# Latent pooling in two parts, with z kept in DRAM between them

## The chip, the core and the metric

The kernel runs on one NeuronCore of a Trainium2 chip (trn2). The time is device microseconds from the program's start to its end. The engines are PE (TensorE), DVE (VectorE), ACT (ScalarE), POOL (GpSimd) and SP (SyncE), each with an instruction stream of its own that is worked off in order; they wait for one another by semaphores. Transfers are issued by SP, ACT and POOL and run on the core's 16 DMA engines.

## The reference, cut to what matters

One layer of a backbone is computed for 256 context tokens (a sequence) and 1024 latent tokens (a grid of 16 rows of 64). All is float32, the width is 1024. For each of the two streams:

```python
h = rmsnorm(x) * (1 + sc1) + sh1                # adaLN
u, v, zb, q, k, rv, rg_f, rg_b, gm = split(h @ w_in)
y_a = gelu(u) * (mix128 @ layernorm(gelu(v)))   # per chunk of 128 tokens
y_b = pool(zb)                                  # below
y_c = silu(rg_f)*norm(ret_f) + silu(rg_b)*norm(ret_b)   # retention, both directions
merged = sig(ga)*y_a + sig(gb)*y_b + sig(gc)*y_c
x = x + gt1 * (merged @ w_out)
h2 = rmsnorm(x) * (1 + sc2) + sh2
x = x + gt2 * peer(h2)                          # 8 heads x 16 experts of 16384 for each token
```

`pool`: the channels of z are in four groups of 256, with windows of 2, 4, 8 and 16. For the latents, `mean` is the sum over a window x window box of the grid around each token, over the count of tokens in it; the result of a group is `(mean - z) @ pool_w[group] * pool_scale`. So a latent token needs z of tokens in other chunks: with the window of 16 an output chunk reads between 5 and 8 of the 8 chunks.

`peer`: each token picks 128 experts (8 heads, 16 each, out of 16384) by product keys. Each expert has a row of `peer_u` (dotted with h2) and one of `peer_v` (summed with softmax x gelu of the dot).

## The kernel before, in words

**Chunks, groups, sections.** The 1280 tokens are 10 chunks of 128 (0 and 1 context, 2 to 9 latent). The work before the experts (the "front") goes by stage and group. Stage 0 computes retention and pooling of the context, stage 1 those of all 8 latent chunks together. Then each group of chunks, `GROUPS = ((0, 1), (2, 3), (4, 5, 6), (7, 8, 9))`, has v and u, the gates, the merge, the output projection, h2 (`Plan.group`, L305), and then its queries and rankings (`queries`, `ranking`). The order in `make_front` (L455): stage 0, group 0, queries 0, stage 1, then for groups 1, 2, 3 the group and its queries.

**The experts.** For each chunk 128 "rows" R are worked off, 1280 in all. A row gathers for 128 token and expert pairs one expert each with an indirect DMA of POOL (L1044: 128 partitions x 2048 floats, u and v together), into one of 6 and later 8 slots. DVE computes the dots with h2 (L1619), ACT gelu and weight (L1085, L1088), and PE sums the weighted v rows in PSUM (L1343), with a matrix made by ACT (L1096). Of the rows 80 to 223 every 16 are "chained": DVE multiplies and adds them (L1631), and PE does one matmul pair with a constant matrix for the 16.

**The order of the work.** `Plan.merge` (L495) puts rows and front into one list of events, and every engine walks that list. The front from the first ranked heads of one group to those of the next is a section; the rows of the earlier group are spread evenly over it, by the largest of the costs (PE, ACT, DVE) that each event carries. Section A runs from group 0's first ranking to group 1's; it holds rows 0 to 255, and its costs sum to 1077.9. In these costs stage 1's z begins at 490.2 and group 1 at 711.0, group 1's queries at 969.3. Section B has rows 256 to 511 and a sum of 733.0; group 2 begins in it at 64.4 and its queries at 501.8. In the third and fourth section lie rows 512 to 895 and the rest.

**Weights.** `ring` has two buffers of 2 MB. SP loads unit u+1 when it comes to the first event of unit u, and after PE has done the last tile of unit u-1 (`load_unit`, L830; the call is at L868). SP works in order: a store or a load that waits holds up all behind it. The units of the part at hand: wz 0, the pooling matrices of windows 2 and 4 (`mlat` 0, 8 blocks of 128x128, 512 KB), wz 1, `mlat` 1 (windows 8 and 16, 25 blocks, 1600 KB), then group 1's first (`wa` 0).

**z and pooling (L275 to L303 of `stage`).** For each half j of the channels (512): eight z tiles (PE 8 matmuls of 128x512 each, ACT copies them to `zb[1]`, arena columns 0 to 4095). Then the box sums, "pm": PE multiplies z (transposed by the product) with the 128x128 blocks of the box matrix, `pool_block(g, o, s)` for output chunk o and source chunk s. There are 15, 22, 34 and 52 blocks for the four windows, each for two halves of the group's 256 channels, so 246 matmuls; a matmul has two records in the trace. A step is one window and four output chunks, with two pm tiles of 512 columns; ACT copies each to `tmp` (three buffers). "pw" multiplies with `pool_w` (L1478), two tiles a step; DVE scales them by the counts and `pool_scale` into `inb` 0 or 1 (L1838), and SP stores them to `pool_scratch` (L925), from where the group's `gb` tiles read them later. pw's scaling waits until the store of two tiles before has landed. `pool_scale` lies in `inb` 2 and 3, `pool_w` (one half) behind column 13824 of the arena.

**Around it.** `gin` (L927) loads a group's normalized input from DRAM, `gln` (L938) the layer norm's weights `lng` and, for groups 0 and 1, the subkeys. For groups 2 and 3 both stand at the end of the group before, ahead of its queries on SP. The rankings that remain at the end of a group's queries ("topb", "topc", DVE; 3.0 each in the plan) fill the next group's v, gate and rg tiles, one a tile (`fill`).

Of the kernel before, what the change touches and what calls it, by code (L numbers as in the profile page):

```python
# [14 lines left out]
P = 128  # L15
# [40 lines left out]
FIRST = (0, 1)  # L56

# [110 lines left out]
class Plan:  # L168
# [56 lines left out]
    def stage(self, G_):  # L225
# [50 lines left out]
        for j in range(2):  # L276
            for i in range(nch):
                ev = self.add("z", 1, ("wz", j, G_), g=G_, i=i, j=j, pe=7.0, act=.6)
                self.at["z", G_, j, i] = ev.t
            if G_ and j:  # L280
                self.add("gin", g=1)
            todo = [(g, half) for g in (2 * j, 2 * j + 1) for half in range(2 if G_ else 1)]
            for n, (g, half) in enumerate(todo):
                unit = ("mlat", j) if G_ else ("mctx",)
                for b in range(2 if G_ else 1):
                    ev = self.add("pm", 1, unit, g=G_, i=g, j=half, h=b, z=step + n,
                                  pe=5.0 if G_ else 2.0, act=.6)
                    self.at["pm", G_, step + n, b] = ev.t
                    if n and b == 0:
                        self.pool_weights(G_, step + n - 1, todo[n - 1])  # L290
            self.pool_weights(G_, step + len(todo) - 1, todo[-1])
            step += len(todo)
# [6 lines left out]
    def pool_weights(self, G_, step, what):  # L299
        n = 2 if G_ else 1  # L300
        ev = self.add("pw", n, g=G_, i=what[0], j=what[1], z=step, y=self.pools, pe=1.8 * n, dve=.7 * n)
        self.pools += n
        self.at["pw", G_, step] = ev.t + n - 1  # L303

    def group(self, k):  # L305
# [77 lines left out]
        if 1 <= k < len(GROUPS) - 1:  # L383
            self.add("gin", g=k + 1)
            self.add("gln", g=k + 1)
# [69 lines left out]
    def make_front(self):  # L455
# [185 lines left out]
def build(nc, a):  # L641
    plan = Plan()
    units, last, at, ins = plan.units, plan.last, plan.at, plan.ins
    with ExitStack() as ctx:
# [32 lines left out]
        pw = view(13 * D + UW, D, "p (g b n) -> p g b n", g=2, b=2)  # L677
# [83 lines left out]
        def bank(t):  # L761
# [4 lines left out]
        yd = nc.dram_tensor("pool_scratch", [NC, P, D], F32, kind="Internal").ap()  # L766
        x1d = nc.dram_tensor("x1_scratch", [NC, P, D], F32, kind="Internal").ap()
# [6 lines left out]
            m8_out m8_in mod_done pk_done modd_out lng_in subk_in psc_in pw_in hT_out hg_in state_in state_out  # L774
# [50 lines left out]
        last_rank = at["rank", 0, 4 * len(GROUPS[0]) - 1]  # L825
        block = ctx.enter_context(nc.Block())

        @block.sync
        def _(sp):
# [36 lines left out]
            for ev in plan.events:  # L866
# [41 lines left out]
                elif k == "z" and ev.i == 0:  # L908
                    if ev.j == 0:
                        for b in (2, 3):  # L910
                            sp.wait_ge(o_out[b], 32 * scans_by(ev.g) // INS)
                        sp.dma_start(psc, a["psc"]).then_inc(s["psc_in"], 16)
                        if ev.g:
                            filled(sp, last_rank)
                    else:
                        filled(sp, at["pw", ev.g, 3 if ev.g else 1])
                    sp.dma_start(pw.rearrange("p g b n -> p (g b n)"), a["poolw"][:, ev.j * D:(ev.j + 1) * D]
                                 ).then_inc(s["pw_in"], 16)
                elif k == "pw":
                    for n in range(ev.n):  # L920
                        b = (ev.y + n) % 2
                        emptied(sp, ev.t + n)
                        for c2 in range(2):
                            c = c2 if ev.g == 0 else CC + 4 * ev.j + 2 * n + c2
                            sp.dma_start(yd[c][:, ev.i * GW:(ev.i + 1) * GW], inb[:, b, c2 * GW:(c2 + 1) * GW]  # L925
                                         ).then_inc(pool_out[b], 16)
# [11 lines left out]
                elif k == "gln":  # L938
                    g = ev.g
                    if g < 2:  # L940
                        filled(sp, at["pw", FIRST[g], 7 if FIRST[g] else 3])
# [9 lines left out]
                elif k == "ln1":  # L951
                    g = ev.g
                    if g < 2:
                        G_ = FIRST[g]
                        emptied(sp, at["pw", G_, 7 if G_ else 3])
                        for b in range(2):
                            sp.wait_ge(pool_out[b], 32 * (2 + 8 * g))
                        for b in range(INS):
                            sp.wait_ge(o_out[b], 32 * scans_by(G_) // INS)
# [90 lines left out]
        def _(eng):  # L1050
# [77 lines left out]
            for ev in plan.events:  # L1128
# [114 lines left out]
                elif k == "z":  # L1243
                    filled(eng, t)
                    if ev.j == 0 and ev.i == 0:
                        eng.wait_ge(s["sm_done"], scans_by(ev.g))
                    A_(zb[ev.g][:, ev.i, :], bank(t), ACT.Copy).then_inc(freed[t % BANKS], 1)
                elif k == "pm":
                    filled(eng, t)
                    n = 2 * ev.z + ev.h if ev.g else ev.z  # L1250
                    if n >= TMPS:
                        filled(eng, at["pw", ev.g, (n - TMPS) // (1 + ev.g)])
                    A_(tmp[:, n % TMPS, :], bank(t), ACT.Copy).then_inc(freed[t % BANKS], 1)
# [8 lines left out]
                elif k == "u":  # L1262
                    filled(eng, t)
                    if ev.g and ev.j == 0 and ev.i == 0:
                        eng.wait_ge(s["h2_done"], BASE[ev.g])
                    A_(A[:, ev.i, ev.j * UW:(ev.j + 1) * UW], bank(t),
                       ACT.Gelu_apprx_tanh).then_inc(freed[t % BANKS], 1)
                elif k in ("ga", "gc", "gb"):
                    filled(eng, t)
                    if k == "ga" and ev.i == 0 and ev.j == 0 and ev.g:  # L1270
                        for c in GROUPS[ev.g - 1]:
                            eng.wait_ge(h2_out[c], 16)
                    if ev.x >= TMPS:
# [44 lines left out]
        def _(pe):  # L1318
# [30 lines left out]
            for ev in plan.events:  # L1349
# [105 lines left out]
                elif k == "pm":  # L1455
                    for i in range(len(STAGES[ev.g])):
                        emptied(pe, at["z", ev.g, ev.i // 2, i])
                    ch = ev.i % 2 * GW
                    room(t)
                    if ev.g:  # L1460
                        ch += ev.h * P
                        blocks = pool_blocks(ev.i // 2)
                        for n in range(LCH // 2):
                            o = ev.j * LCH // 2 + n
                            here = [(c, pool_block(ev.i, o, c)) for c in range(LCH)]
                            done = group(bank(t)[:, n * P:(n + 1) * P],
                                         [(zb[1][:, c, ch:ch + P],
                                           ring[:, ev.u % 2, blocks.index(b) * P:(blocks.index(b) + 1) * P])
                                          for c, b in here if b])
                        done.then_inc(full[t % BANKS], 1)  # L1470
                    else:
                        wc = ring[:, ev.u % 2, 0:2 * D].rearrange("p (g s t) -> p g s t", g=G, s=CC)
                        for b in range(2):
                            done = group(bank(t)[:, b * CTX:(b + 1) * CTX],
                                         [(zb[0][:, c, ch + b * P:ch + (b + 1) * P], wc[:, ev.i, c, :])
                                          for c in range(CC)])
                        done.then_inc(full[t % BANKS], 1)
                elif k == "pw":  # L1478
                    pe.wait_ge(s["pw_in"], 16 * (before(ev.g, 2, 2) + ev.i // 2 + 1))
                    for b in range(1 + ev.g):  # L1480
                        emptied(pe, at["pm", ev.g, ev.z, b])
                    for n in range(ev.n):
                        room(t + n)
                        for c2 in range(2):
                            pairs = []
                            for b in range(2):
                                if ev.g:
                                    src = tmp[:, (2 * ev.z + b) % TMPS, (2 * n + c2) * P:(2 * n + c2 + 1) * P]
                                else:
                                    src = tmp[:, ev.z % TMPS, b * CTX + c2 * P:b * CTX + (c2 + 1) * P]  # L1490
                                pairs.append((src, pw[:, ev.i % 2, b, :]))
                            done = group(bank(t + n)[:, c2 * GW:(c2 + 1) * GW], pairs)
                        done.then_inc(full[(t + n) % BANKS], 1)
# [80 lines left out]
        def _(dve):  # L1574
# [133 lines left out]
            for ev in plan.events:  # L1708
# [110 lines left out]
                elif k == "pw":  # L1819
                    if ev.z == 0:  # L1820
                        dve.wait_ge(s["psc_in"], 16 * (before(ev.g, 1, 1) + 1))
                        for b in range(2):
                            dve.wait_ge(o_out[b], 32 * scans_by(ev.g) // INS)
                    scale = psc[:, ev.i * GW:(ev.i + 1) * GW].unsqueeze(1).to_broadcast([P, 2, GW])
                    for n in range(ev.n):
                        y = ev.y + n
                        filled(dve, t + n)
                        if y >= 2:
                            dve.wait_ge(pool_out[y % 2], 32 * (y // 2))
                        if ev.g == 0:  # L1830
                            v.tensor_tensor(inb[:, y % 2, :].rearrange("p (c d) -> p c d", c=2),
# [201 lines left out]
```

## Time and profile before

| | |
|---|---|
| median of 3 runs | 4669.1 us (4667.02 to 4670.47) |
| span of the profiled execution, first to last instruction | 4668.9 us |
| PE / DVE / ACT / POOL busy | 81% / 60% / 35% / 35% of the span |
| granted clock of PE, mean | 0.855 |
| DMA | 1672.72 MB, 358 GB/s; the expert gathers (queue 0) 1342.26 MB |
| POOL's wait before gathers | 2988.3 us, most of it for PE's row matmuls (1826.6) |

The profile's page shows 40 equal slices of the span. PE's busy share is 9 tenths in most slices of the first half and falls to 6 in the last quarter; the DMA share rises from 5 and 6 to 9. The first gather starts at 518 us. PE's busy share can hide waits, as the ends of matmuls are modelled; the timeline shows the gaps. The granted clock 1.0 is 2.4 GHz, 0.5 is 1.2 GHz.

### The profile page before, as it was taken

What the parts mean: (1) busy time and instruction counts of PE and PEld (TensorE: products, weight loads), DVE (VectorE), ACT (ScalarE), POOL (GpSimd) and SP (SyncE); (2) the same over time, 40 slices, a digit from 0 to 9 for tenths busy, and PEclk for the clock granted to TensorE, in tenths of its full rate; (3) what the DMA queues carried; (4) which work ended last, traced back from release to release, by engine and by line L of the source; (5) the groups of instructions that cost most, each with busy time, mean ns of one, the idle gap of its engine ahead of it and who ended that gap; (6) DMA issues with size and microseconds to landing.
All of it is one profiled execution on the core that took longest, in us unless ns stands there. A gap on an engine that the chain in (4) does not pass through costs nothing. (4 is left out here: it accounts for less than half of the span.)

```text
span 4668.9 us, 44491 instructions
## 1 busy us (share of the span) xinstructions
PE 3795.0 (81%) x12065; PEld 1585.2 (34%) x12065; DVE 2791.6 (60%) x6341; ACT 1638.7 (35%) x5132; POOL 1624.3 (35%) x1312
## 2 busy tenths in 40 slices
PE   6899899898998779999785897888777556666666
PEld 4645455565644323353321231333222111111110
DVE  1112577566676685654699656544578994544444
ACT  4210344332112243432344433323434453333333
POOL 0000033222222233333343434444344445555554
PEclk8999999999999879999886997999777666666666
DMA  6655688888999889999999999999999999999998
GB/s 258 227 189 185 230 320 318 296 297 329 361 385 390 337 322 403 388 381 381 383 392 355 401 394 364 418 385 402 415 391 396 386 403 405 415 421 415 415 421 353
DMA packets 289467, 1672.72 MB, mean 358 GB/s; under 512 B 29312, under 2 KB 71360, under 8 KB 111424
## 3 DMA queue, kind: packets, MB, share of 16 engines
q0 software_dynamic: 184320, 1342.26, 71.9%
q1 hardware_dynamic: 96736, 304.18, 17.3%
q10 hardware_dynamic: 8160, 23.43, 1.5%
q8 instruction: 97, 1.59, 0.1%
q14 instruction: 154, 1.26, 0.1%
HBM read 1631.98 MB, written 37.78 MB: 358 GB/s over the span
## 5 line engine op out<-in xcount | busy, mean ns | idle before, releaser
L1044 POOL DMA_INDIRECT slots<-in_peer,idxR x1280 | 1618.0, 1264 | 2988.3 <-PE ps L1343 1826.6
L1343 PE MATMUL ps<-slots,lhs 128*64 128x512 f32 x4544 | 1507.7, 778 | 681.6 <-ACT lhs L1096 678.5
L1619 DVE CUSTOM_DVE_ANT_0 slots<-slots,h2R 128x1024 f32<-128x1024 f32 x1280 | 1546.4, 1224 | 764.7 <-issue 688.3
L1327 PE MATMUL ps<-ring,arena 128*128 128x512 f32 (+2 forms) x4300 | 1563.0, 521 | 40.4 <-DMA ring<-in_wq 20.9
L1327 PEld LDWEIGHTS ps<-ring,arena 128*128 128x128 f32 x4300 | 788.9, 196 | 839.6 <-issue 777.9
L1343 PEld LDWEIGHTS ps<-slots,lhs 128*64 128x64 f32 x4544 | 298.0, 160 | 1789.4 <-ACT lhs L1096 1560.5
L1085 ACT ACTIVATE gelus<-dots 128x1 f32<-128x1 f32 x1280 | 256.2, 200 | 1490.7 <-DVE dots L1619 1486.7
L1096 ACT ACTIVATE lhs<-fold,wgts 128x64 f32<-128x64 f32 x1136 | 395.2, 348 | 37.1
L1088 ACT ACTIVATE wgts<-gelus,gsmR 128x1 f32<-128x1 f32 x1280 | 377.1, 295 | 42.4 <-ACT gelus L1085 0.3
L1327 PE MATMUL ps<-ring,slots 128*128 128x512 f32 (+1 forms) x704 | 250.8, 518 | 0.3 <-DMA ring<-in_wz 0.3
L1631 DVE SCALAR_TENSOR_TENSOR slots<-slots,wgts 128x1024 f32<-128x1024 f32 x135 | 173.1, 1282 | 74.6 <-ACT wgts L1088 69.0
L1327 PEld LDWEIGHTS ps<-ring,slots 128*128 128x128 f32 x704 | 134.1, 191 | 114.1 <-issue 106.1
L1275 ACT ACTIVATE tmp<-ps 128x512 f32<-128x512 f32 x60 | 35.8, 597 | 286.7 <-PE ps L1327 286.7
L1327 PE MATMUL ps<-arena,ring 128*128 128x512 f32 x256 | 115.2, 605 | 8.1 <-DMA arena<-hT_scratch 8.1
L1887 DVE SCALAR_TENSOR_TENSOR tmp<-tmp,ps 128x512 f32<-128x512 f32 x40 | 27.5, 688 | 154.6 <-ACT tmp L1280 154.6
L1619 DVE DVE_READ_ACCUMULATOR2_ANT dots<- 128x1 f32 x1280 | 106.0, 83 | 0.0
L1117 ACT ACTIVATE gsmR<-es,rsum 64x8 f32<-64x8 f32 x320 | 95.0, 297 | 8.1 <-DVE rsum L1706 0.9
L1299 ACT ACTIVATE arena<-ps 128x512 f32<-128x512 f32 x40 | 23.8, 595 | 195.9 <-PE ps L1327 195.8
L1280 ACT ACTIVATE tmp<-ps 128x512 f32<-128x512 f32 x40 | 23.9, 597 | 189.3 <-PE ps L1327 189.3
L1085 ACT ACT_TABLE_LOAD x59 | 75.7, 1283 | 22.4 <-DVE dots L1619 21.5
L1442 PE MATMUL ps<-arena,tmp 128*128 128x256 f32 x160 | 53.2, 415 | 36.4 <-DVEq L1811 18.3
L1805 DVE SCALAR_TENSOR_TENSOR arena<-arena,gch,ps 128x256 f32<-128x256 f32 x80 | 34.9, 478 | 68.8 <-PE ps L1448 66.1
(196 smaller groups left out, 2293.4 us busy)
## 6 DMA issues: line engine op xcount, KB each, us to landing
ring<-in_whead SPq DMA_DIRECT2D x24, 2048.0 KB, 11.4
ring<-in_wa SPq DMA_DIRECT2D x24, 2048.0 KB, 11.2
ring<-in_wq SPq DMA_DIRECT2D x16, 2048.0 KB, 17.4
slots<-in_peer,idxR POOLq DMA_INDIRECT x1280, 12.4
ring<-in_wlate SPq DMA_DIRECT2D x16, 1024.0 KB, 6.9
ring<-in_wgc SPq DMA_DIRECT2D x16, 1024.0 KB, 10.0
ring<-in_wgb SPq DMA_DIRECT2D x8, 2048.0 KB, 11.6
ring<-in_wout SPq DMA_DIRECT2D x8, 2048.0 KB, 11.3
```

The source lines that it names most:

```text
L1044: g.indirect_dma_start(out=slot(R), out_offset=None, in_=a["peer"], in_offset=bass.IndirectOffsetOnAxis(ap=idxR[:, p % KEEP, g2, col:col + ...
L1085: st.link(A_(gelus[:, n:n + 1], dots[:, n:n + 1], ACT.Gelu_apprx_tanh))
L1088: weights = A_(wgts[:, n:n + 1], gelus[:, n:n + 1], ACT.Copy, scale=gsmR[:, p % KEEP, g2, col:col + 1])
L1096: A_(lhs[:, n, :], fold[:, :], ACT.Copy, scale=wgts[:, n:n + 1]).then_inc(s["w_done"], 1)
L1117: done = A_(gsmR[i * HALF:(i + 1) * HALF, p % KEEP, g2, h * 8:h * 8 + 8], es[there, z % 2, hd, :].rearrange("p (q i) -> p i q", i=2)[:, i, :],
L1275: A_(tmp[:, ev.x % TMPS, :], bank(t), ACT.Tanh, scale=0.5).then_inc(freed[t % BANKS], 1)
L1327: done = mm(out, lhsT, rhs, start=n == 0, stop=n == len(pairs) - 1)
L1343: done = mm(ps[j * HALF:(j + 1) * HALF, g2, :], weights, slot(R)[:, D + j * UW:D + (j + 1) * UW], start=start, stop=stop)
L1442: mm(out, sm[:, ev.i % 2, r * P:(r + 1) * P], vv[ev.g][:, cs[r], :], start=True, stop=False)
L1619: v.tensor_tensor_reduce(out=u, in0=u, in1=h2R[:, g2, :], scale=1.0, scalar=0.0, op0=ALU.mult, op1=ALU.add, accum_out=dots[:, R % LHS:R % ...
L1631: v.scalar_tensor_tensor(out=here, in0=here, scalar=wgts[:, n:n + 1], in1=slot(R - 1)[:, D:2 * D], op0=ALU.mult, op1=ALU.add).then_inc(s[" ...
L1805: st.step(v.scalar_tensor_tensor(out=S[:, r, 1 - b, :], in0=S[:, r, b, :], scalar=gch[:, n:n + 1], in1=bank(t + 1)[:, r * DV:(r + 1) * DV] ...
```

## The change

Stage 1 keeps z and does pooling only for output chunks 0 and 1 of the latents (pair 0, group 1's). z, 2 MB for each channel half, is stored to DRAM. The pairs 1, 2 and 3 (chunks 2 to 7 of the latents, groups 2 and 3) are pooled behind group 1's queries and ahead of group 2 (`rest`): z is loaded back into the same place, half by half, `mlat`, `pool_w` (now at column 10240) and `pool_scale` are loaded again. A step is now one window and one pair: one pm tile with both channel halves, one pw tile. Each pm tile of the second part takes one part of the ranking (`fill(1)`). The layer norm's weights of group 2 are loaded after the pooling. The number of matmuls, scalings and stores of pooling stays as it was.

```diff
+PAIRS = ((0,), (0,), (1, 2, 3))
+POOLED = 2
...
+    def pooling(self, phase, j, step):
+        todo = [(g, q) for g in (2 * j, 2 * j + 1) for q in PAIRS[phase]]
+        for n, (g, q) in enumerate(todo):
+            ev = self.add("pm", 1, ("mlat", j) if phase else ("mctx",), g=phase, i=g, j=q, z=step + n,
+                          pe=5.0 if phase else 2.0, act=.6)
+            self.at["pm", phase, step + n] = ev.t
+            if n:
+                self.pool_weights(phase, step + n - 1, todo[n - 1])
+            if phase == POOLED:
+                self.fill(1)
+        self.pool_weights(phase, step + len(todo) - 1, todo[-1])
+        return step + len(todo)
+
+    def rest(self):
+        step = 0
+        for j in range(2):
+            self.add("zl", j=j)
+            step = self.pooling(POOLED, j, step)
...
+        ev = self.add("pw", 1, g=phase, i=what[0], j=what[1], z=step, y=self.pools, pe=1.8, dve=.7)
...
             self.add("gin", g=k + 1)
-            self.add("gln", g=k + 1)
+            if k + 1 != POOLED:
+                self.add("gln", g=k + 1)
...
         for k in range(1, len(GROUPS)):
+            if k == POOLED:
+                self.rest()
+                self.add("gln", g=k)
             self.group(k)
...
+                    if ev.g and ev.i == LCH - 1:
+                        emptied(sp, ev.t)
+                        sp.dma_start(zd[ev.j], zb[1].rearrange("p c d -> p (c d)")).then_inc(s["z_out"], 16)
+                elif k == "zl":
                     if ev.j == 0:
+                        sp.wait_ge(s["z_out"], 32)
+                        sp.wait_ge(s["h2_done"], BASE[POOLED])
+                        for c in GROUPS[POOLED - 1]:
+                            sp.wait_ge(h2_out[c], 16)
+                            filled(sp, at["h2c", c])
+                    else:
+                        filled(sp, at["pm", POOLED, last_pool[POOLED] // 2])
+                    sp.dma_start(zb[1].rearrange("p c d -> p (c d)"), zd[ev.j]).then_inc(s["zl_in"], 16)
+                    if ev.j == 0:
+                        sp.wait_ge(s["in_free"], takes_by[POOLED])
                         sp.dma_start(psc, a["psc"]).then_inc(s["psc_in"], 16)
+                        filled(sp, at["rank", POOLED - 1, 4 * len(GROUPS[POOLED - 1]) - 1])
                     else:
+                        filled(sp, at["pw", POOLED, last_pool[POOLED] // 2])
+                    sp.dma_start(pw[POOLED].rearrange("p g b n -> p (g b n)"), a["poolw"][:, ev.j * D:(ev.j + 1) * D]
                                  ).then_inc(s["pw_in"], 16)
...
                 elif k == "gln":
                     g = ev.g
+                    if g <= POOLED:
+                        filled(sp, at["pw", g, last_pool[g]])
+                    if g == 1:
+                        sp.wait_ge(s["z_out"], 32)
...
                 # ACT, event "z"
+                    if ev.g and ev.j and ev.i == 0:
+                        eng.wait_ge(s["z_out"], 16)
                     A_(zb[ev.g][:, ev.i, :], bank(t), ACT.Copy).then_inc(freed[t % BANKS], 1)
...
                 # PE, event "pm"
+                    if ev.g == POOLED:
+                        pe.wait_ge(s["zl_in"], 16 * (ev.i // 2 + 1))
```

## Rows read from the trace of the kernel before

**Rows 1.** Sections: us; busy PE, PEld, DVE, ACT, POOL; PEclk, DMA share, GB/s.

```profile
518.00:1610.00 1092.00, 984.61 (x3607) 566.86 (x3605) 749.02 (x1608) 347.35 (x1099) 295.44 (x256) 0.96 0.88 333
1610.00:2476.00 866.00, 757.00 (x2336) 302.77 (x2332) 592.97 (x1526) 333.95 (x1027) 318.36 (x256) 0.92 0.96 378
...
3650.00:4669.00 1019.00, 662.98 (x1568) 109.52 (x1566) 594.84 (x1191) 390.26 (x1314) 522.57 (x384) 0.65 0.99 405
```

**Rows 2.** The tile idxR: the expert gathers of POOL.

```profile
L1044 POOL DMA_INDIRECT slots<-in_peer,idxR x1280: 932/1064/2032, 518.3 to 4642.6; - x183
```

**Rows 3.** The page: queue 0, and the rows' dot on VectorE.

```profile
q0 software_dynamic: 184320, 1342.26, 71.9%
...
L1619 DVE CUSTOM_DVE_ANT_0 slots<-slots,h2R 128x1024 f32<-128x1024 f32 x1280 | 1546.4, 1224 | 764.7 <-issue 688.3
```

**Rows 4.** Stages, the same columns as rows 1.

```profile
518.00:1019.00 501.00, 454.10 (x1794) 279.00 (x1793) 354.61 (x944) 210.57 (x686) 136.50 (x120) 0.97 0.83 300
1019.00:1234.00 215.00, 200.46 (x894) 130.85 (x893) 144.37 (x205) 49.09 (x153) 62.71 (x53) 0.98 0.88 330
1234.00:1610.00 376.00, 330.05 (x922) 157.01 (x921) 250.03 (x461) 87.69 (x260) 96.22 (x84) 0.94 0.96 380
1610.00:1700.00 90.00, 54.23 (x148) 15.97 (x144) 84.17 (x284) 37.13 (x110) 27.18 (x25) 0.65 0.88 325
...
1750.00:2260.00 510.00, 485.30 (x1491) 203.98 (x1490) 287.36 (x553) 186.87 (x568) 184.99 (x146) 0.98 0.98 389
2260.00:2476.00 216.00, 171.25 (x574) 66.03 (x572) 182.38 (x586) 86.28 (x274) 86.87 (x72) 0.88 0.97 390
```

**Rows 5.** Waits from 1019 to 1234 us (z and pooling): total, times, longest.

```profile
POOL slots L1044 <- DVE slots L1631: 142.4, 50, 11.2
...
DVE inb L1838 <- DMA pool_scratch<-inb: 17.0, 5, 4.7
```

**Rows 6.** Waits from 1750 to 2260 us (group 2).

```profile
POOL slots L1044 <- PE ps L1343: 284.3, 68, 8.4
```

**Rows 7.** Timeline of PE from 2000 us: start, us, what.

```profile
2011.61 1.94 PE L1343 MATMUL ps<-slots,lhs 128*64 128x512 f32 x8
2013.48 7.13 PE L1327 MATMUL ps<-ring,arena 128*128 128x512 f32 x16
```

**Rows 8.** Groups by shape, PE, 1019 to 1234 us: busy, mean; idle before.

```profile
L1327 PE MATMUL ps<-ring,arena 128*128 128x512 f32 x256 | 110.5, 592 | 0.0
L1327 PE MATMUL ps<-ring,arena 128*128 128x128 f32 x492 | 56.7, 276 | 1.8 <-ACT arena L1247 1.8
L1327 PE MATMUL ps<-arena,tmp 128*128 128x256 f32 x127 | 31.2, 402 | 12.8 <-ACT tmp L1253 12.8
```

**Rows 9.** Timeline of PE from 1095 us, behind its longest wait.

```profile
1116.77 5.84 PE L1327 MATMUL ps<-arena,tmp 128*128 128x256 f32 x16 [10.94 <-ACT tmp L1253]
```

**Rows 10.** Timeline of SP from 1060 us: start, time to issue, what.

```profile
1075.28 0.33 SPq L855 DMA_DIRECT2D ring<-in_wz  x1
...
1180.21 4.13 SPq L855 DMA_DIRECT2D ring<-in_wa  x1
```

**Rows 11.** DMA issues from 1019 to 1234 us: KB each, us to landing.

```profile
ring<-in_wz SPq DMA_DIRECT2D x1, 2048.0 KB, 14.1
ring<-in_wa SPq DMA_DIRECT2D x1, 2048.0 KB, 16.6
```

**Rows 12.** The tile in_wz: landing of the four loads of z's weights.

```profile
DMA to landing us min/median/max: 8.2/11.8/17.0
```

**Rows 13.** DMA issues of the whole span: the store of the masks.

```profile
mask_scratch<-slots ACTq DMA_DIRECT2D x1, 1024.0 KB, 4.4
```

**Rows 14.** Timeline of SP from 1505 us: inputs, issued ahead of a unit.

```profile
1506.53 5.32 SPq L937 DMA_DIRECT2D arena<-hT_scratch  x3
```

**Rows 15.** Timeline of PE from 1515 us: the unit's first tile.

```profile
1537.12 8.16 PE L1327 MATMUL ps<-ring,arena 128*128 128x512 f32 x14 [11.29 <-DMA ring<-in_wq]
```

**Rows 16.** Columns as rows 1, 1111 to 1121 us: granted clock 0.50.

```profile
1111.00:1121.00 10.00, 4.23 (x10) 3.45 (x11) 10.00 (x15) 2.77 (x10) 4.05 (x4) 0.50 0.86 309
```

More of the change, by code:

```diff
@@ L281, in stage @@
                 self.add("gin", g=1)
[L282 to L292, printed above, removed]
+            step = self.pooling(G_, j, step)
+    def pooling(self, phase, j, step):
[15 more added lines that the diff above has]
+            step = self.pooling(POOLED, j, step)
     def fill(self, n=2):
@@ L825, in build @@
         last_rank = at["rank", 0, 4 * len(GROUPS[0]) - 1]
+        last_pool = [2 * 2 * len(pairs) - 1 for pairs in PAIRS]
+        pools_by = [sum(4 * len(pairs) for pairs in PAIRS[:phase + 1]) for phase in range(len(PAIRS))]
+        takes_by = [min(e for e, (what, c, _) in enumerate(ins) if c in GROUPS[g]) for g in range(len(GROUPS))]
         block = ctx.enter_context(nc.Block())
@@ L1249, in _ @@
                     filled(eng, t)
[L1250 to L1253, printed above, removed]
+                    if ev.g == POOLED and ev.z == 0:
+                        eng.wait_ge(s["tmp_free"], 10 * BASE[POOLED])
+                        for c in GROUPS[POOLED - 1]:
+                            eng.wait_ge(h2_out[c], 16)
+                    if ev.z >= TMPS:
+                        filled(eng, at["pw", ev.g, ev.z - TMPS])
+                    A_(tmp[:, ev.z % TMPS, :], bank(t), ACT.Copy).then_inc(freed[t % BANKS], 1)
                 elif k == "v":
@@ L1455, in _ @@
                 elif k == "pm":
-                    for i in range(len(STAGES[ev.g])):
-                        emptied(pe, at["z", ev.g, ev.i // 2, i])
-                    ch = ev.i % 2 * GW
-                    room(t)
[L1460 to L1473, printed above, removed]
+                    if ev.g == POOLED:
+                        pe.wait_ge(s["zl_in"], 16 * (ev.i // 2 + 1))
+                    else:
+                        for i in range(len(STAGES[ev.g])):
+                            emptied(pe, at["z", ev.g, ev.i // 2, i])
@@ new lines, in _ @@
+                    room(t)
+                    for b in range(2):
+                        ch = ev.i % 2 * GW + b * P
+                        if ev.g:
+                            blocks = pool_blocks(ev.i // 2)
+                            for n in range(2):
+                                here = [(c, pool_block(ev.i, 2 * ev.j + n, c)) for c in range(LCH)]
+                                done = group(bank(t)[:, (2 * b + n) * P:(2 * b + n + 1) * P],
+                                             [(zb[1][:, c, ch:ch + P],
+                                               ring[:, ev.u % 2, blocks.index(m) * P:(blocks.index(m) + 1) * P])
+                                              for c, m in here if m])
+                        else:
+                            wc = ring[:, ev.u % 2, 0:2 * D].rearrange("p (g s t) -> p g s t", g=G, s=CC)
@@ L1480, in _ @@
[L1480 to L1493, printed above, removed]
+                    pe.wait_ge(s["pw_in"], 16 * (2 * ev.g + ev.i // 2 + 1))
@@ L1494, in _ @@
+                    emptied(pe, at["pm", ev.g, ev.z])
+                    room(t)
+                    for c2 in range(2):
+                        done = group(bank(t)[:, c2 * GW:(c2 + 1) * GW],
+                                     [(tmp[:, ev.z % TMPS, b * CTX + c2 * P:b * CTX + (c2 + 1) * P],
+                                       pw[ev.g][:, ev.i % 2, b, :]) for b in range(2)])
+                    done.then_inc(full[t % BANKS], 1)
                 elif k in ("v", "u", "ga", "rg", "gb"):
@@ L1820, in _ @@
                     if ev.z == 0:
[L1821 to L1831, printed above, removed]
[L1832 to L1834 removed]
+                        dve.wait_ge(s["psc_in"], 16 * (ev.g + 1))
```

90 lines of the change are left out of this document (52 added, 38 removed).

## The prediction, made before the changed kernel had run

> **What bounds the kernel now.** The stages come first [rows 1]. The first expert gather starts at 518 us, the last at 4643 us [rows 2], and each of the 1280 moves 1342 / 1280 = 1.05 MB [rows 3]. In the last section, where little else runs, 384 gathers take 1019 us, some 2.6 us each, with the DMA at 0.99: there the gathers are the bound. Between rows 0 and 256 (section A) one takes 1092 / 256 = 4.27 us, between 256 and 512 (section B) 3.38 us. The change takes work from A and gives it to B, so the question is what each of the two waits for.
>
> In A's stretch of z and pooling, 1019 to 1234 us, PE is busy 200 of 215 us and the DMA 0.88 [rows 4]. The gathers wait there for VectorE's sums (142 us) [rows 5], and those are held back by the order of the program: PE is the bound. In the rest of A (group 1, two chunks for each 2 MB of weights, and its first queries) PE has 88% and the DMA 0.96: near both.
>
> B has three parts [rows 4]. From 1610 to 1700 VectorE is the bound (84 of 90 us, ranking). From 1750 to 2260, group 2, PE has 485 of 510 us and the DMA 0.98. Which one is it? POOL waits 284 us for PE's row matmuls [rows 6], and PE's timeline runs without a gap, 7.13 us of a tile, then two rows in 1.9 us, 0.93 a row [rows 7]. So PE is the bound there too. From 2260 to 2476 the DMA has 0.97, VectorE 182 and PE 171 of 216 us: mixed.
>
> **The change, part by part.** The plan spreads 256 rows over each section by its own costs (A 1077.9, B 733.0); the moved tiles carry 12 x 5.0 + 12 x 1.8 = 81.6.
>
> *Taken from A.* The box sums are 246 matmuls (492 records, 56.7 us, 0.115 each [rows 8]). Those of output chunks 0 and 1 stay: 3 + 5 + 7 + 11 = 26 blocks for two channel halves, 52 matmuls. 194 leave: 388 x 0.115 = 44.7 us. Of the pooling weights (31.2 us) three quarters leave, 23.5 us. PE's waits in this stretch, 12.8 us in three, one of 10.9 [rows 8, 9], go too: VectorE stood behind the stores of the two output buffers (17 us) [rows 5], and four tiles of output queue little. What stays is z 110.5, box sums 12.0, weights 7.8, chain ends 3, four waits of 0.9, less 2 of overlap: 135 us.
>
> *What loses its cover.* Pooling hid the next weights: the second z unit was issued at 1075.3 and had 47 us of pooling ahead of it, group 1's first unit, at 1180.2, had 54 [rows 10]. Now two steps stand behind z's first half: 32 x 0.115 + 16 x 0.246 + 1.7 of short waits = 9.3 us. SP issues the 2 MB store of z ahead of the 2 MB load. The load alone took 14.1 us here [rows 11] (8.2 to 17.0 for all four of its kind [rows 12]), a 1 MB store 4.4 [rows 13]. I take 20 us for both: PE waits 11. Behind the second half stand 13.9 us of work, and on SP the store, 1 MB of normalized input and the 2 MB unit: 26 us (16.6 for the unit behind the input [rows 11], and the store), so 12. Bounds: below, no wait; above, by the stretch where 1.5 MB of input, 0.5 MB and a 2 MB unit were issued from 1506.5 and PE had the unit at 1537.1 [rows 14, 15], 30.6 us for 4 MB: 21 and 24. After PE's wait of 10.9 us the weights' 16 matmuls took 5.84 us, where 16 x 0.246 is 3.9 [rows 9], with the granted clock at 0.50, that is 1.2 GHz [rows 16]: 3 us more for each wait. Together 29 (0 to 55). ScalarE also waits for the first store before it overwrites z; that store is ahead of the unit for which PE waits anyway, and PE has only chain ends to do for rows there: nothing more.
> From z to group 1: 135 + 29 = 164 us where there were 214: **-50**.
>
> *Rows moved within A.* The rows get 8% denser in what is left. Heads: from 116.4 to 126.0 rows, +9.5, chained on VectorE (355 of 501 us busy): +3 (0 to 9). Group 1 and queries: 87.1 to 94.3, +7.1, between nothing and 4.27 us each; 1.5, as PE and DMA are both nearly full: +11 (0 to 30). The layer norm's 0.5 MB leave SP's queue ahead of the query unit for which PE waited 11.3 us [rows 15]: -3 (-11 to 0). **A: -50 + 3 + 11 - 3 = -39** (-90 to +15).
>
> *Added to B.* Twelve steps. First half: box sums 13.4 us (58 matmuls), weights 11.8, 12.8 rows x 0.93: PE 37. VectorE: 12.8 rows x 1.3 (1.22 for the dot [rows 3] and the read of its sum), 12 scalings of 0.5, and six parts of ranking that now fill these steps, 3.0 each in the plan: 41. Second half: 136 matmuls 31.4, 11.8, 11.9: PE 55. 96 us. The first half's input (z, constants, weights) lands behind the ranking's stage. The second's doesn't: SP must store the last tile, so VectorE must have scaled it, before it loads 2 MB over the buffer, while PE, its rows too, stands. 12 us (8.2 to 17.0 [rows 12]), 1 for SP, 3 of slow clock: 16 (8 to 25).
> 25.6 rows are done within these steps and leave the others: 2.3 from the ranking at 1.3, 15.3 from group 2 at 0.93, 8 from the queries at 2 (0.93 to 2.6): -33 (-24 to -66). **B: 96 + 16 - 33 = +79** (+38 to +97).
>
> The later sections keep rows and work. ScalarE's 12 copies go with PE's. The new DMA is 4.2 MB out and 4.2 back for z, 2.2 of pooling constants, 1.0 of pooling weights, 0.5 of scales, 12 MB: 30 us at the last section's 405 GB/s if nothing had room; A's z stretch has 0.12 of its time. I count it in the waits alone.
>
> **Sum:** -39 + 79 = +40. The profiled execution spans 4668.9 us, the median is 4669.1. **4709 us.** In short: PE bounds both sections, so what moves is worth nothing, and three waits for 2 MB are new where one of 10.9 us goes. About 0.2% (9 us) is what can be told from no change.
>
> The Trainium skill, page "DMA: Bandwidth & Descriptors", section "Anatomy of one DMA — SWDGE (gpsimd) path", gives a DMA about 2.0 us and its bytes over 436 GB/s, 6.8 us for 2 MB; no load of z's weights here was under 8.2 [rows 12]. By it the sum would be some 20 us less, an estimate of 4689.
>
> **The rivals.**
> *1. B is bound by the gathers; faster.* Place: group 2 and its queries, DMA 0.98 and 0.97. Then PE's new tiles and wait cost nothing, and B grows by its new bytes: z 4.2, constants 2.2, weights and scales 1.5, 7.9 MB at B's 378 GB/s [rows 1] = 21 us. -39 + 21 = -18: **4651**. It decides once B grows by less than 39. For it: 389 GB/s in group 2 against 405 at the end. Against it: what POOL waits for and the timeline without gaps [rows 6, 7]. The Trainium skill, page "Perfetto Trace Analysis", section "Identifying the Most-Contended Engine", says that a kernel whose busiest engine changes may gain from interleaving its regimes; PE at 0.95 in group 2 agrees only in part. Chance 0.21.
> *2. The loads land early.* The gathers stop while PE waits and leave the DMA to SP: no waits in A (-79 + 3 + 11 - 3 = -68), 8 us in B (+71): **4672**, no change. For it: the landing of 8.2. Against: 14.1 in this stretch. Chance 0.14.
> *3. SP's queue is as crowded as at 1506 us.* Waits of 55 us in A, its 7 rows at 3 us, no gain from the layer norm's weights: -79 + 55 + 3 + 21 = 0; B 96 + 25 - 33 = +88: **4757**. For it: group 1 asks 2 MB for each 14 us. Chance 0.17.
> That nothing moves isn't a case: each engine's order is written out by the program.
>
> **How the numbers follow.** Forecast 0.43, rivals 0.21, 0.14, 0.17; 0.05 is left, 0.03 of it faster. Faster 0.21 + 0.03 = 0.24; same 0.14; slower 0.43 + 0.17 + 0.02 = 0.62. The forecast alone has 4685 to 4735. 8 in 10 reach over rival 1 and to the edge of rival 3: **4645 to 4755**.
>
> **What the profile after would show.** Gather 256 (counted from 0) at 1571 us for 1610 now, gather 512 at 2516 for 2476. From z to group 1 some 164 us, with two waits of PE near 11 us for weights. A stretch of pooling of some 112 us behind group 1's queries, with one wait for z's load. Group 2 with 15 fewer gathers and PE as full. It is wrong if gather 512 is before 2476 (rival 1), if no wait for weights shows (rival 2), or if gather 256 isn't earlier (rival 3).

## The result and the profile after

The changed kernel takes 4696.05 us (median of 4 runs, 4689.84 to 4701.55), the kernel before 4668.85: a ratio of 1.0061, interval 1.0048 to 1.0074, so 27 us slower. The forecast was +40, 4709 us.

The starts of the gathers, read off POOL's timeline of the one profiled execution, say where. Gather 256 starts at 1568.5 us (before 1610.5), gather 512 at 2495.0 (2476.5), gather 896 at 3674.0 (3649.9). A is 37 us shorter (forecast -39), B is 60.5 longer (+79), the third section 5.6 longer (0), and from gather 896 to the last the length is the same within 1 us. The first gather starts 5 us earlier.

PE's timeline after, from z to group 1 (start, length, what; in brackets the wait before it and what ended it):

```profile
1030.48 20.76 PE L1380 MATMUL ps<-ring,arena 128*128 128x512 f32 x48
...
1091.32 3.62 PE L1380 MATMUL ps<-arena,tmp 128*128 128x256 f32 x16
1105.82 15.89 PE L1380 MATMUL ps<-ring,arena 128*128 128x512 f32 x32 [10.88 <-DMA ring<-in_wz]
...
1165.00 8.28 PE L1380 MATMUL ps<-ring,arena 128*128 128x128 f32 x72 [0.88 <-ACT arena L1292]
1173.11 3.62 PE L1380 MATMUL ps<-arena,tmp 128*128 128x256 f32 x16
1193.92 9.35 PE L1380 MATMUL ps<-ring,arena 128*128 128x512 f32 x16 [17.18 <-DMA ring<-in_wa]
```

Pooling has shrunk to two short pieces, and behind each PE stands, 10.9 and 17.2 us, for a weight unit. The stretch takes 163.4 us from the first z tile to group 1 (1030.5 to 1193.9). Behind the second wait 16 records took 9.35 us where 7.13 is usual [rows 7], behind the first 32 took 15.89 us. The DMA engines were not idle while PE stood: in the 14.8 us up to the end of the first wait they had a share of 1.00, and POOL issued five gathers (columns as rows 1).

```profile
1091.00:1105.80 14.80, 3.93 (x21) 3.18 (x19) 10.32 (x16) 1.59 (x5) 4.80 (x5) 0.78 1.00 418
```

On SP's timeline the stores stand ahead of the loads:

```profile
1087.44 0.33 SPq L942 DMA_DIRECT2D z_scratch<-arena  x1
1087.82 0.43 SPq L875 DMA_DIRECT2D ring<-in_wz  x1
...
1164.77 0.33 SPq L942 DMA_DIRECT2D z_scratch<-arena  x1
1165.14 3.40 SPq L978 DMA_DIRECT2D arena<-hT_scratch  x2
1168.59 15.01 SPq L875 DMA_DIRECT2D ring<-in_wa  x1
```

The same in the list of DMA issues, 1030 to 1200 us (KB each, us to landing): the load of z's weights takes 18.0 us, 14.1 before [rows 11].

```profile
z_scratch<-arena SPq DMA_DIRECT2D x2, 2048.0 KB, 11.3
ring<-in_wa SPq DMA_DIRECT2D x2, 2048.0 KB, 20.7
ring<-in_wz SPq DMA_DIRECT2D x1, 2048.0 KB, 18.0
```

Section B by stage behind the ranking, columns as rows 1:

```profile
1660.00:1792.00 132.00, 109.65 (x632) 74.33 (x631) 90.69 (x229) 54.34 (x169) 40.45 (x37) 0.90 0.90 345
1792.00:2277.00 485.00, 472.95 (x1444) 202.22 (x1440) 243.98 (x442) 160.86 (x487) 166.89 (x126) 0.99 0.95 371
2277.00:2495.00 218.00, 183.43 (x602) 72.98 (x601) 178.79 (x572) 83.93 (x268) 80.26 (x70) 0.91 0.98 389
```

The first line is the new pooling: 132 us with 37 gathers. Its one long wait stands in the middle, for z's second half. The view names no releaser, but SP issued that load at 1714.70 us and it took 13.6 us to land, which is 1728.3, when PE goes on. PE, SP and the list of DMA issues from 1640 to 1800 us:

```profile
1708.31 2.00 PE L1380 MATMUL ps<-arena,tmp 128*128 128x256 f32 x8
1728.36 7.53 PE L1380 MATMUL ps<-ring,arena 128*128 128x128 f32 x40 [18.06 <-issue]
...
1677.50 37.15 SPq L966 DMA_DIRECT2D pool_scratch<-inb  x12
1714.70 0.44 SPq L952 DMA_DIRECT2D arena<-z_scratch  x1
...
arena<-z_scratch SPq DMA_DIRECT2D x1, 2048.0 KB, 13.6
```

PE's work in this stretch by shape: the box sums with the wait ahead of them, and the rows with their waits for ScalarE's matrices.

```profile
L1380 PE MATMUL ps<-ring,arena 128*128 128x128 f32 x388 | 51.3, 296 | 18.1 <-issue 18.1
L1396 PE MATMUL ps<-slots,lhs 128*64 128x512 f32 x148 | 38.3, 623 | 4.3 <-ACT lhs L1139 4.3
```

Group 2 has 485 us and 126 gathers. In the kernel before the same stretch, from its first tile to its first query, has 534 us and 153. The queries behind it had 238 us and 77 gathers and now have 218 and 70:

```profile
1704.00:2238.00 534.00, 507.65 (x1551) 211.63 (x1550) 314.27 (x628) 202.47 (x616) 195.93 (x153) 0.97 0.96 382
2238.00:2476.00 238.00, 193.25 (x636) 74.88 (x634) 190.75 (x600) 91.73 (x293) 93.68 (x77) 0.89 0.97 390
```

### The profile page after: what moved, and what is told of

Same layout as the page of the kernel before. It is cut to its first block and busy times, and to the rows that moved or that the text cites. A ratio compares the mean times of both kernels' runs of the same rounds, so it can differ in the third digit from the quotient of the medians.

```text
span 4694.0 us, 44470 instructions
## 1 busy us (share of the span) xinstructions
PE 3786.4 (81%) x12065; PEld 1585.4 (34%) x12065; DVE 2790.4 (59%) x6341; ACT 1636.3 (35%) x5130; POOL 1626.0 (35%) x1312
## 5 line engine op out<-in xcount | busy, mean ns | idle before, releaser
L1380 PE MATMUL ps<-ring,arena 128*128 128x512 f32 (+2 forms) x4300 | 1554.7, 520 | 72.5 <-issue 18.1
L1128 ACT ACT_TABLE_LOAD x60 | 77.0, 1283 | 18.1 <-DVE dots L1664 17.2
L1914 DVE SCALAR_TENSOR_TENSOR arena<-tmp,arena 128x512 f32<-128x512 f32 x20 | 13.9, 693 | 114.5 <-ACT tmp L1328 107.6
```

Source lines behind the costliest of these rows:

```text
L1128: st.link(A_(gelus[:, n:n + 1], dots[:, n:n + 1], ACT.Gelu_apprx_tanh))
L1380: done = mm(out, lhsT, rhs, start=n == 0, stop=n == len(pairs) - 1)
```

## The experiments

All are compared with the kernel before on the same chip; their intervals are 4 to 7 us either way in five rounds, 7 to 8 in three. So the times decide what is over that, and the traces show the place. A trace is one execution, and its length can be some us off the median of its kernel: e_rows's is 11 us above it, e_load_first's and d_g3's 6 below. In kernels that don't touch a stretch its length still varies: heads 501.6 to 504.7, group 1 with its queries 369.6 to 381.7, B 861.7 to 867.7, the third section 1170.7 to 1174.0. This table was worked out from each trace: the starts of gathers 0, 256, 512, 896 and the last, PE's first z tile and its first tile of group 1.

```
                heads   z+pooling  group 1+q.   B      third  last   (us)
before          501.9   214.1      376.2        866.0  1173.4 992.7
changed         516.8   163.4      374.6        926.5  1179.0 993.6
e_steps         504.7   209.2      381.7        865.5  1170.7 994.4
e_rows          519.2   199.3      381.8        869.5  1172.1 994.6
e_load_first    513.6   142.4      384.3        922.6  1176.3 992.9
e_prefetch      517.7   165.1      378.4        910.1  1178.1 994.9
v_both          517.2   144.8      379.3        911.3  1177.6 994.3
v_rows          513.4   162.5      375.2        911.6  1177.8 993.1
v_scan          513.7   155.0      395.9        914.0  1179.8 994.6
b_scan          507.8   216.8      388.8        864.7  1174.0 994.7
d_z             501.9   255.8      375.8        861.7  1171.7 992.6
d_g1            504.3   214.5      409.5        867.7  1173.2 993.9
d_g2            504.4   214.6      379.7        903.5  1173.8 992.8
d_g3            501.6   214.3      369.6        862.4  1199.0 993.6
```

**e_steps: the new steps, nothing moved.**

```diff
-PAIRS = ((0,), (0,), (1, 2, 3))
+PAIRS = ((0,), (0, 1, 2, 3), ())
...
-            if k == POOLED:
-                self.rest()
...
-                        sp.dma_start(zd[ev.j], zb[1].rearrange("p c d -> p (c d)")).then_inc(s["z_out"], 16)
```

> The new shape of the steps alone (one window and one pair of chunks for each box-sum and weight tile), with all four pairs pooled in stage 1 and nothing stored, loaded back or moved. Theory (PE is the bound, what hurts are new waits for 2 MB): the work is that of before, only the 10.9 us wait behind the output stores may go, so z and pooling take 203 to 214 us and the kernel 4658 to 4669 us. Rival (the new steps are themselves slower, as each of the 16 waits for its own copy and store): stretch of z and pooling 220 us or more, kernel 4675 or more.

Measured: ratio 0.9994 (0.9985 to 1.0003), z and pooling 209.2 us, the time at the upper end of the theory's range, the stretch inside its own. The shape of a step is neutral; what the change costs comes from the move.

**e_rows: the new spread of the rows, nothing moved.**

```diff
-                                  pe=5.0 if G_ else 2.0, act=.6)
+                                  pe=.6 if G_ else 2.0, act=.6)
...
-        ev = self.add("pw", n, g=G_, i=what[0], j=what[1], z=step, y=self.pools, pe=1.8 * n, dve=.7 * n)
+        ev = self.add("pw", n, g=G_, i=what[0], j=what[1], z=step, y=self.pools,
+                      pe=1.1 * n if G_ else 1.8, dve=.7 * n)
```

> The kernel before with lower costs in the plan for stage 1's pooling (by 81.6 in sum, as the change takes out), so that the rows are spread as in the changed kernel's section A, and no work is moved. Theory as predicted: +3 us in the heads, +8 to +11 in group 1 and its queries, some 4 less in the z and pooling stretch, 4677 to 4680. Second reading, from the changed kernel's trace, where the heads took 15 us more and group 1 2 us less: heads +15, group 1 and queries 0, z and pooling -5, 4679 too, but in another place. Rival (a row moved within A costs nothing): 4667 to 4671.

Measured: 1.0000 (0.9991 to 1.0009), 4671.8 us, the rival's range in the time; both readings that asked for 4677 us or more missed. The places are nearer the second reading: heads 519.2, as in the changed kernel, z with pooling 14.8 us shorter than before, and group 1 at the upper edge of its scatter. Part of those 14.8 us is the wait of 10.9 us, which isn't in this trace. The profiled execution was the slowest of twelve, 4682.6 us, and its section A is 8 us longer than before, so the trace alone would say that the spread costs something. The times say that it costs nothing beyond their 4 us.

**e_load_first: the weight unit ahead of z's store.**

```diff
-                    if ev.g and ev.i == LCH - 1:
-                        emptied(sp, ev.t)
-                        sp.dma_start(zd[ev.j], zb[1].rearrange("p c d -> p (c d)")).then_inc(s["z_out"], 16)
+                elif k == "pm" and ev.g == 1 and ev.first:
+                    emptied(sp, at["z", 1, ev.i // 2, LCH - 1])
+                    sp.dma_start(zd[ev.i // 2], zb[1].rearrange("p c d -> p (c d)")).then_inc(s["z_out"], 16)
```

> The changed kernel, with each store of z issued behind the load of the next weight unit instead of ahead of it. Theory (the store ahead of the load is what makes PE wait): the waits of 10.9 and 17.2 us before in_wz and in_wa fall to about 5 and 10, the kernel is 12 to 16 us faster than the changed one, 4682. Rival (the loads are late because pooling no longer covers them and the gathers take the bandwidth, whatever the order): waits stay within 3 us of 10.9 and 17.2, kernel 4693 to 4699.

Measured: 1.0024 (1.0015 to 1.0033), 4681.4 us, 15 to 17 us less than the changed kernel. PE's timeline:

```profile
1096.21 15.70 PE L1380 MATMUL ps<-ring,arena 128*128 128x512 f32 x32 [3.16 <-DMA ring<-in_wz]
...
1171.05 8.83 PE L1380 MATMUL ps<-ring,arena 128*128 128x512 f32 x16 [4.12 <-DMA ring<-in_wa]
```

3.2 and 4.1 instead of 10.9 and 17.2: it was the store ahead of the load. From the list of DMA issues, 1030 to 1200 us:

```profile
z_scratch<-arena SPq DMA_DIRECT2D x2, 2048.0 KB, 18.8
ring<-in_wz SPq DMA_DIRECT2D x1, 2048.0 KB, 11.2
```

z's unit lands in 11.2 us, and the stores now take 18.8, for which PE doesn't wait. The stretch is 21 us shorter than in the changed kernel and A 14.5, as group 1 is 10 us longer, 3 more than its scatter reaches; no run tells why.

**e_prefetch: z's second half loaded early, into another place.**

```diff
-                        filled(sp, at["pm", POOLED, last_pool[POOLED] // 2])
-                    sp.dma_start(zb[1].rearrange("p c d -> p (c d)"), zd[ev.j]).then_inc(s["zl_in"], 16)
+                    if ev.j == 0:
+                        sp.dma_start(zb[1].rearrange("p c d -> p (c d)"), zd[0]).then_inc(s["zl_in"], 16)
...
+                    if ev.j == 0:
+                        sp.dma_start(arena[:, 7 * D:10 * D], zd[1][:, 0:3 * D]).then_inc(s["zl2_in"], 16)
+                        sp.dma_start(arena[:, 11 * D:12 * D], zd[1][:, 3 * D:4 * D]).then_inc(s["zl2_in"], 16)
```

> The changed kernel, with z's second half loaded into another part of the arena, issued behind the last query, so that its load no longer waits for the first half's last tile. Theory: PE's wait of 18.1 us and the slow clock behind it (3 us) go, the kernel is 18 to 21 us faster than the changed one, 4676. Rival (B is paced by the gathers, which catch up behind a wait of PE): less than 6 us of it show in the time, 4690 or more, and the gathers of group 2 take as much longer as the wait is shorter.

Measured: 1.0038 (1.0024 to 1.0052), 4689.7 us, 6 us less than the changed kernel by the medians and 11 by the ratios. So the theory's 18 to 21 us didn't show in the time, which lies between it and the rival; B is 16.4 us shorter. The wait of 18.1 is gone, and a smaller one shows that it had hidden:

```profile
1736.95 2.63 PE L1388 MATMUL ps<-arena,tmp 128*128 128x256 f32 x8 [3.88 <-DMA arena<-in_poolw]
```

The trace decides between the two. From gather 256 to group 2's first tile it has 207.9 us where the changed kernel has 223.9, and group 2 has 485.1 us for 484.9: it gives nothing back, so the gathers don't catch up behind PE, and the rival is out. What the time lacks lies in A, which is 6 us longer in this trace than in the changed kernel's, though nothing of it was edited. On top of the other repair (v_both for e_load_first) the same edit is worth 11 us in B and 10 in the time.

**v_both: both repairs.** (The two edits above together.)

> The changed kernel with both repairs: weight units loaded ahead of z's stores, and z's second half loaded into another place behind the last query. Theory (three waits of PE are what the change adds; A without them is 1040 us, B 906 to 910): 24 to 28 us less than the changed kernel, 4668 to 4672, no difference from before. If the moved work were worth something beyond that (PE not the bound in B), it would be 4660 or less. Rival (the repairs don't add up, since what one gains the gathers take in the other): 4678 or more.

Measured: 1.0002 (0.9991 to 1.0012), 4671.6 us: no difference from before, as the theory had it. The repairs add up: by the ratios they are worth 17 and 11 us alone and 28 together. Waits of 4.4, 5.2 and 3.9 us are left, 13.5 in all, near the one of 10.9 in the kernel before. What remains balances: A is 51 us shorter, B and the third section 45 and 4 us longer.

**The price of PE's work in four places: d_z, d_g1, d_g2, d_g3.** Six tiles' matmuls are done twice, for instance in group 2:

```diff
+                    if ev.g == 2 and k in ("v", "u") and ev.j == 0:
+                        group(bank(t), [(hTg(ev.g)[:, kk, ev.i * P:(ev.i + 1) * P], w[:, kk, :])
+                                        for kk in range(KD)])
                     group(bank(t), [(hTg(ev.g)[:, kk, ev.i * P:(ev.i + 1) * P], w[:, kk, :])
                                     for kk in range(KD)]).then_inc(full[t % BANKS], 1)
```

> The kernel before with the eight matmuls of six z tiles of section A done twice (42 us of TensorE work at 2.4 GHz, results unchanged). It measures what TensorE work costs in this stretch. Theory (PE is the bound there): 40 to 42 us slower, 4710. Rival (the rows' chain on VectorE or the loads are the bound): 25 or less.

> The kernel before with the eight matmuls of six tiles of group 1 (section A, two chunks for each unit of weights) done twice, 42 us of TensorE work. Here PE has 88% and the DMA 0.96. If PE paces this stretch, 36 or more slower, 4708; if loads and gathers do, 15 or less, 4685. I expect 25, 4697.

> The kernel before with the eight matmuls of six tiles of group 2 (section B) done twice, 42 us of TensorE work. Theory as predicted (PE is the bound in B): 36 to 42 us slower, 4706 to 4711. From the prefetching run, where 66.6 us of moved work made B 44 us longer: two thirds, 28 us, 4697. Rival (the gathers are the bound in B): 10 us or less, 4680.

> The kernel before with the eight matmuls of six tiles of group 3 (third section, 384 rows) done twice, 42 us of TensorE work. There the DMA share is 0.97 and PE has 80%: if the gathers pace this section, 5 to 15 us slower, 4680; if PE does, 36 or more, 4706.

Measured, for 42 us of work: beside z 1.0074 (1.0057 to 1.0091), 35 us; in group 1 1.0078 (1.0061 to 1.0096), 36 us; in group 2 1.0070 (1.0055 to 1.0085), 33 us; in group 3 1.0053 (1.0036 to 1.0070), 25 us. The stretches themselves grew by 41, by 33 (from a mean of 376), by 38 (B, from 865) and by 26 us (third section, from 1172.5). In group 2 the DMA's share falls with it, where gathers as the bound would have kept it up (columns as rows 1, of d_g2):

```profile
1700.00:2280.00 580.00, 551.50 (x1657) 229.95 (x1658) 321.26 (x656) 204.71 (x625) 199.95 (x156) 0.98 0.90 355
```

So PE paces z, group 1 and group 2, the last hardly less than the first. The times of z and group 2, 35 and 33 us, are below the theory's 40 and 36, by less than their interval of 7 to 8 us. Group 3, where PE has 80% and the DMA 0.97, passes on some 60%, between the two cases named for it. My guess of 25 us for group 1 was too low.

**v_rows: more rows beside z.**

```diff
-                ev = self.add("z", 1, ("wz", j, G_), g=G_, i=i, j=j, pe=7.0, act=.6)
+                ev = self.add("z", 1, ("wz", j, G_), g=G_, i=i, j=j, pe=10.4 if G_ else 7.0, act=.6)
```

> The changed kernel with both repairs, and z's tiles of stage 1 at a plan cost of 10.4 instead of 7.0, which leaves 119 rows ahead of z instead of 125 (before: 116) and puts 47 instead of 36 beside it. Theory (the denser rows are what makes the heads 10 to 15 us longer, 1.3 to 1.6 us a row): heads 6 to 10 us shorter, z stretch 0 to 5 longer, kernel 4664 to 4668. Rival (the 12 us of the heads are scatter or something else): no change, 4671.

Measured: 1.0016 (1.0006 to 1.0026), some 6 us more than v_both, at the edge of what the two intervals can tell, and against theory and rival. The heads became 4 us shorter, z with pooling 18 longer. PE's waits from 1028 to 1190 us (total, times, longest), and the landing of that unit:

```profile
PE ps L1388 <- DMA ring<-in_wa: 15.5, 1, 15.5
PE ps L1404 <- DVE slots L1684: 5.7, 2, 4.6
...
ring<-in_wa SPq DMA_DIRECT2D x1, 2048.0 KB, 33.9
```

In v_both the wait for in_wa was 5.2 and the unit landed in 15.3 us. From 1080 to 1195 us the DMA moved 418 GB/s in v_rows and 373 in v_both. So with 12 more gathers beside z the weights come late, and the chain ends wait for VectorE.

**v_scan, b_scan: fewer rows between the scans' steps,** in v_both and in the kernel before.

```diff
-                ev = self.add("sA", 2, g=G_, h=h, i=it, z=self.scans, pe=1.9, act=.6, dve=1.0)
+                ev = self.add("sA", 2, g=G_, h=h, i=it, z=self.scans, pe=1.0, act=.6, dve=1.0)
...
-                ev = self.add("sB", 2, g=G_, h=h, i=it, z=self.states, pe=2.8, act=1.4, dve=1.0)
+                ev = self.add("sB", 2, g=G_, h=h, i=it, z=self.states, pe=1.4, act=1.4, dve=1.0)
```

> The same with other plan costs for stage 1's and 0's scans (1.0 and 1.4 instead of 1.9 and 2.8), so that 22 instead of 38 rows lie between the scans' steps, where PE waits for VectorE. Theory: PE's waits in the scans (37 us in 16) fall by 10 or more and the kernel by 5 to 12 us, 4659 to 4666. Rival (those waits are the scan's own latency, whatever rows lie between): 4671 or more, as the rows only go elsewhere.

> The kernel before with the same scan costs: 19 instead of 36 rows between the scans' steps. It tells whether what the run before this one gains has to do with the change. Theory: the same gain, 4658 to 4666. Rival: nothing, 4670.

Measured: 1.0039 (1.0027 to 1.0051) and 1.0035 (1.0023 to 1.0047), both some 17 us slower, v_scan than v_both and b_scan than the kernel before. The theory fell: PE's waits for VectorE in the scans are 31.8 us in b_scan for 34.7 before, and 38.0 in v_scan for 32.8 in v_both. They don't hang on how many rows lie between. Seven rows each went to group 1, which grew by 13 us in b_scan and 17 in v_scan, and in v_scan z with pooling grew by 10, with a wait of 16.1 us for in_wa (5.2 in v_both). PE's waits in group 1 and its queries, in b_scan (1240 to 1628 us) and, last two lines, in the kernel before (1234 to 1610):

```profile
PE ps L1327 <- DMA ring<-in_wq: 13.1, 1, 13.1
PE ps L1540 <- DVE arena L1941: 12.1, 1, 12.1
PE ps L1327 <- DMA ring<-in_wgc: 10.4, 2, 9.1
...
PE ps L1327 <- DMA ring<-in_wq: 11.3, 1, 11.3
PE ps L1540 <- DVE arena L1941: 5.5, 1, 5.5
```

The wait for in_wgc, which isn't among those of the kernel before, and the longer one for VectorE (L1540) would cover the 13 us. That the added gathers hold up in_wgc, as they do in_wa in v_rows, fits, but no run shows it for this unit.

## Why the prediction came out as it did

**Which engine bounds the sections:** right, and now measured, since 42 us of PE's work cost 41 us of z's stretch, 33 of group 1's and 38 of B. Rival 1, a B paced by the gathers, is out: it asked for B + 21 us and for group 2's work to cost nothing.

**Work taken from A:** z with pooling was to take 164 us and took 163.4. That it comes out to the us is luck in part. What leaves was sized right, about 134 us being left where 135 was foreseen. But of the new waits 11 and 12 us were foreseen and 10.9 and 17.2 came, and against these 5 us too few stand 4 too many for the slow clock, 6 foreseen and 1.6 found inside the stretch. The second wait was under-sized because the input and the unit behind the store took 28.8 us (16.6 before, and the store), not 26, and 12.0 us of PE's work covered it, not 13.9. That PE waits because of the store is shown by e_load_first. The estimate by the Trainium skill's page "DMA: Bandwidth & Descriptors", section "Anatomy of one DMA — SWDGE (gpsimd) path", was 6.8 us for 2 MB. That fit is for transfers which GpSimd issues, and SP issues these. They took 11.2 us with the load issued first and 18.0 behind the store, with the gathers running both times, so the estimate is too short by 4 and 11 us. The measurement decides.

**Rows within A:** the heads were mis-sized, +3 foreseen and +15 found, outside my upper end of 9; five kernels with the denser spread have 513.6 to 519.2 us, six without it 501.6 to 504.7. The trace splits the 15 us: PE is busy 6 us more, for ten more rows, and waits 9 us more, of which 3 for ScalarE's matrices, 3 for VectorE's sums and 3 for VectorE in the scans. PE's waits in the heads that changed most, before (first line) and after:

```profile
PE ps L1343 <- ACT lhs L1096: 2.2, 5, 0.8
...
PE ps L1396 <- ACT lhs L1139: 5.4, 7, 1.8
PE ps L1396 <- DVE slots L1676: 2.5, 1, 2.5
```

Why the denser spread brings these waits stays open. It isn't the rows' place between the scans' steps, by v_scan and b_scan, and it isn't their number alone: v_scan has 120 rows in the heads, as many as the kernel before, and takes 513.7 us. Group 1 and its queries were foreseen at +8 and are at -2 here, +3 as a mean over the kernels with the denser spread. So A's -37 for -39 is luck as well: the heads are 12 us over their term and group 1 is 10 under its own.

**The pooling in B:** its size was 112 us and is 133. The step that failed was the count of rows. The twelve parts of ranking that fill the pooled tiles carry 3.0 each in the plan too, 36 in all. Before, they lay behind group 2's first tile. So the stretch has (81.6 + 36) x 256 / 814.6 = 37 rows, not 25.6, and group 2 loses 27, not 15.3. The rows took PE 38.3 us there, 24 foreseen. The box sums took 51.3 where 44.8 was foreseen, and the wait for z 18.1 where 13 was.

**Rows leaving group 2 and its queries:** foreseen -14 us for 15.3 rows of group 2, found -49 for 27, so 1.8 us a row instead of 0.93. PE is busy 35 us less there, 1.3 a row, and idle 12 us where it was 26. The price from one piece of the timeline without gaps was a lower end; I had the higher end at 2.6. The queries gave 21 us for 7 rows, where 16 for 8 was foreseen. So of the 18.5 us between +79 and +60.5 the pooling makes +20, group 2 -35, the queries -5 and the ranking ahead +1.

**The third section** was to stay, and is 4 to 7 us longer in all kernels that move the pooling, whatever their waits. No run tells why.

**The rivals' prices:** the upper end of 55 us for the waits in A, which rival 3 uses too, is some 4 us more than its terms give, 21 + 24 and 6 for the clock. Nothing hangs on it, as gather 256 came 42 us earlier and rival 3 is out. Rival 2 is out too: it let the gathers stop while PE waits, and in the 14.8 us up to the end of the wait for in_wz five were issued, with the DMA at 1.00, and the unit took 18.0 us to land.

**The sum:** A -37, B +60.5, third +5.6, and 5 us of an earlier start. The forecast's reason holds: what moves costs PE in B about what it costs in A, and new waits of 10.9, 17.2 and 18.1 us stand against one of 10.9. Cutting the three to 13.5 us in all brings back the whole loss (v_both) and nothing more. That its total was 13 us too high comes from several terms that missed, with either sign, the largest being the rows that leave group 2.

## What to carry to other kernels

Moving work between stages pays the difference of its price in the two, and that price can be measured by doing a few tiles twice in each place. Before a stage is cut short, look at what its length hid: here pooling had covered two loads of 2 MB, and a store put ahead of each of them cost 15 to 17 us of the kernel's time for both. When a plan spreads one kind of work by the costs of another, anything moved, fillers too, shifts that spread, and has to be counted.

## What the runs showed of the hardware

PE's share and the DMA's were both near 0.95 in group 2 (0.95 and 0.96), and PE set the pace there: six doubled tiles cost 38 of 42 us in B, and the DMA's share fell to 0.90. In the stretch of z, where the DMA had 0.88 and a doubled tile cost its full price too, 12 more gathers still held up a 2 MB load: it landed in 33.9 us for 15.3, and PE waited 10 us longer. So room in the mean share of a stretch doesn't say that a load at its end comes in time.

The Trainium skill's page "Perfetto Trace Analysis", section "Optimization Strategy" (the prediction names the section ahead of it), says that where the most-contended engine changes over time, interleaving those regimes may gain. Here PE set the pace where the work was taken and where it was given, so there was nothing to gain by it; only the third section, with 25 of 42 us, would agree in part.
